# Expert weights fetched in tiles of wider rows, with groups of 512 hidden units computed in pairs

### Which function is being tuned?

```python
def swiglu(h, wg, wu, wd):
    return (jax.nn.silu(h @ wg) * (h @ wu)) @ wd

def moe(h, w_router, wg, wu, wd):
    logits = (h @ w_router).astype(jnp.float32)
    top_v, top_i = lax.top_k(logits, TOP_K)
    wts = jax.nn.softmax(top_v, axis=-1)
    gate = jnp.sum(jax.nn.one_hot(top_i, N_EXPERTS, dtype=jnp.float32) * wts[..., None], axis=-2)
    acc = jnp.zeros(h.shape, jnp.float32)
    for e in range(N_EXPERTS):
        acc = acc + gate[..., e, None] * swiglu(h, wg[e], wu[e], wd[e])
    return acc.astype(h.dtype)
```

### What was edited?

Groups of 512 hidden units are made in pairs; the seventh group stays single. For a pair, a gate or up tile has 1024 columns and half of the contraction (pieces of 4 KB), two tiles of each kind; the products of the first half stay in PSUM until the second half is added. A down tile puts two consecutive rows on one partition (pieces of 8 KB), and the turning of the hidden units picks every second column to match. Every tile is still 2 MB and there are still 21 for an expert. The two down products of a pair follow the next pair's gate and up. One semaphore now counts used tiles in the order of the ring. The scatter writes banks 6, 7, 4, 5, and VectorE adds its results after the products of both groups of the first pair.

```diff
-MOE_ORDER = [(0, 0), (1, 0)] + [x for g in range(1, NG) for x in ((0, g), (1, g), (2, g - 1))] + [(2, NG - 1)]
+GATE, UP, DOWN = range(3)
+MOE_TILES = []
+for g in range(0, NG - 1, 2):
+    MOE_TILES += [(GATE, g, 0), (GATE, g, 1), (UP, g, 0), (UP, g, 1)] + [(DOWN, d, 0) for d in (g - 2, g - 1) if g]
+MOE_TILES += [(GATE, NG - 1, 0), (UP, NG - 1, 0)] + [(DOWN, d, 0) for d in range(NG - 3, NG)]
+assert NG % 2 and len(MOE_TILES) == EXPERT_TILES
...
         def slot_view(s, shape):
+            if shape == "wide":
+                return ring[:, s, :].rearrange("p (c f) -> p c f", c=NC // 2)
             if shape == "up":
                 return ring[:, s, :].rearrange("p (c f) -> p c f", c=NC)
+            if shape == "pairs":
+                return ring[:, s, :].rearrange("p (h m) -> p h m", h=2)
             return ring[:, s, :].rearrange("p (q n) -> p q n", q=FS)
...
+        def tile_of(kind, g, half=0):
+            return MOE_TILES.index((kind, g, half))
+        def used(i, kind, g, half=0):
+            return i * EXPERT_TILES + (tile_of(kind, g, half) + 1)
+        def moe_tile(weights, j):
+            kind, g, half = MOE_TILES[j]
+            w = weights[kind]
+            if kind == DOWN:
+                return w.rearrange("(g h p r) n -> p g h (r n)", h=2, p=P, r=2)[:, g], "pairs"
+            w = w.rearrange("(c p) f -> p c f", p=P)
+            if g == NG - 1:
+                return w[:, :, g * FG:(g + 1) * FG], "up"
+            return w[:, 4 * half:4 * half + 4, g * FG:(g + 2) * FG], "wide"
...
                 if j >= NSLOT:
-                    kind, g = MOE_ORDER[j - NSLOT]
-                    sp.wait_ge((mg_ps, mgu_ps, mdn_ps)[kind], i * NG + (g + 1))
+                    sp.wait_ge(tile_used, i * EXPERT_TILES + (j - NSLOT + 1))
                 elif not isinstance(i, int) or i > 0:
-                    kind, g = MOE_ORDER[j + 2 * NSLOT]
-                    sp.wait_ge((mg_ps, mgu_ps, mdn_ps)[kind], (i - 1) * NG + (g + 1))
-                kind, g = MOE_ORDER[j]
-                src, shape = ffn_tile(*weights, 3 * g + kind)
+                    sp.wait_ge(tile_used, (i - 1) * EXPERT_TILES + (j - NSLOT + 1 + EXPERT_TILES))
+                src, shape = moe_tile(weights, j)
                 sp.dma_start(slot_view(s, shape), src).then_inc(tile_in[s], 16)
...
-            def gate_at(k):
-                q = (k + 2) % 4
+            def place(kind, odd, k):
+                q = (k + 2 * (kind == GATE) + 2 * (odd and k >= 4)) % 4
                 return slice(CT * q, CT * (q + 1)), slice(256 * (k // 4), 256 * (k // 4 + 1))
-            def up_at(k):
-                q = k % 4
-                return slice(CT * q, CT * (q + 1)), slice(256 * (k // 4), 256 * (k // 4 + 1))
-            BANK_STARTS = {2: [(kind, k) for kind in range(2) for k in range(4)],
-                           3: [(0, 0), (0, 1), (0, 2), (0, 3), (1, 4), (1, 5), (1, 2), (1, 3)]}
-            def item_up(i, first, g, nt):
-                if g == 0:
-                    pe.wait_ge(xe_sb, i * 2 + 2)
-                if g == 1:
-                    pe.wait_ge(so_added, i * NC + NC)
-                if g >= 2:
-                    pe.wait_ge(mhid, i * (2 * NG) + 2 * (g - 1))
-                elif g == 0 and not first:
-                    pe.wait_ge(mhid, i * (2 * NG))
-                wait_expert_tile(pe, i, MOE_ORDER.index((0, g)))
-                wg = slot_view(MOE_ORDER.index((0, g)) % NSLOT, "up")
-                wu = slot_view(MOE_ORDER.index((1, g)) % NSLOT, "up")
-                def quads(calls, mark=None):
+            def products(kind, g, k, c, w, start):
+                t, h = divmod(k, 2)
+                rows, at = place(kind, g % 2 == 1, k)
+                return mm(banks[rows, 2 * kind + g % 2, at], xe[:, c, CT * t:CT * (t + 1)], w[:, 256 * h:256 * (h + 1)],
+                          start=start, stop=(c == NC - 1), skip_group_check=True)
+            def pair_tile(i, kind, g, half, nt):
+                wait_expert_tile(pe, i, tile_of(kind, g, half))
+                w = slot_view(tile_of(kind, g, half) % NSLOT, "wide")
+                for c in range(4 * half, 4 * half + 4):
+                    for odd in range(2):
+                        for k in range(4):
+                            last = products(kind, g + odd, k, c, w[:, c % 4, FG * odd:FG * (odd + 1)], c == 0)
+                    if nt == 3:
+                        for odd in range(2):
+                            for k in (4, 5):
+                                last = products(kind, g + odd, k, c, w[:, c % 4, FG * odd:FG * (odd + 1)], False)
+                last.then_inc(tile_used, 1)
+            def last_group(i, g, nt):
+                wait_expert_tile(pe, i, tile_of(GATE, g))
+                wg, wu = (slot_view(tile_of(kind, g) % NSLOT, "up") for kind in (GATE, UP))
+                for c in range(NC):
+                    for k in range(4):
+                        last = products(GATE, g, k, c, wg[:, c], c == 0)
+                if nt == 2:
+                    last.then_inc(tile_used, 1)
+                wait_expert_tile(pe, i, tile_of(UP, g))
+                if nt == 3:
                     for c in range(NC):
-                        for kind, k in calls:
-                            t, h = divmod(k, 2)
-                            rows, at = (gate_at, up_at)[kind](k)
-                            last = mm(banks[rows, 2 * kind + g % 2, at], xe[:, c, CT * t:CT * (t + 1)],
-                                      (wg, wu)[kind][:, c, 256 * h:256 * (h + 1)],
-                                      start=(c == 0 and (kind, k) in BANK_STARTS[nt]), stop=(c == NC - 1),
-                                      skip_group_check=True)
-                            if c == NC - 1 and (kind, k) == mark:
-                                last.then_inc(mg_ps, 1)
-                    return last
-                quads([(0, k) for k in range(4)], mark=(0, 3) if nt == 2 else None)
-                wait_expert_tile(pe, i, MOE_ORDER.index((1, g)))
-                if nt == 3:
-                    quads([(0, 4), (0, 5), (1, 4), (1, 5)], mark=(0, 5))
-                quads([(1, k) for k in range(4)]).then_inc(mgu_ps, 1)
+                        for k in (4, 5):
+                            last = products(GATE, g, k, c, wg[:, c], False)
+                        if c == NC - 1:
+                            last.then_inc(tile_used, 1)
+                        for k in (4, 5):
+                            products(UP, g, k, c, wu[:, c], c == 0)
+                for c in range(NC):
+                    for k in range(4):
+                        last = products(UP, g, k, c, wu[:, c], c == 0 and (k >= 2 or nt == 2))
+                last.then_inc(tile_used, 1)
             def item_turn(i, first, g, nt, after):
                 pe.wait_ge(mhid, i * (2 * NG) + 2 * (g + 1))
-                if g == 0 and not first:
-                    pe.wait_ge(so_added, i * NC + 5)
+                if g < 2 and not first:
+                    pe.wait_ge(so_added, i * NC + (5 + g))
                 for f in range(2):
-                    last = tr(banks[:, 6 + g % 2, P * f:P * (f + 1)], mhn[:, g % 2, P * f:P * (f + 1)], ident)
+                    last = tr(banks[:, 6 + g % 2, P * f:P * (f + 1)], mhn[:, g % 2, f:256:2], ident)
+                third = slice(64, 128) if g % 2 else slice(0, 64)
                 for f in range(2 * (nt - 2)):
                     last = tr(banks[:, 6 + g % 2, 256 + 64 * f:256 + 64 * (f + 1)],
-                              mhn[0:64, g % 2, 256 + P * f:256 + P * (f + 1)], ident[0:64, 0:64])
+                              mhn[third, g % 2, 256 + f:512:2], ident[third, third])
...
-            OUT_BANKS = (6, 7, 1, 3)
+                last.then_inc(tile_used, 1)
+            OUT_BANKS = (6, 7, 4, 5)
...
-                for g in range(NG):
-                    item_up(i, first, g, nt)
-                    if g == 1:
-                        pe.wait_ge(G_ready, i + 1)
-                    if g == NG - 1 and not isinstance(i, int):
-                        rows_of_x(1, 3, 4)
-                        pe.wait_ge(mhid, i * (2 * NG) + 2 * NG)
-                        rows_of_x(0, 2)
-                    if g:
+                pe.wait_ge(xe_sb, i * 2 + 2)
+                if not first:
+                    pe.wait_ge(mhid, i * (2 * NG))
+                for g in range(0, NG - 1, 2):
+                    for kind in (GATE, UP):
+                        for half in range(2):
+                            pair_tile(i, kind, g, half, nt)
+                    if g == 0:
+                        if not first:
+                            scatter(i - 1, before)
+                    else:
+                        if g == 2:
+                            pe.wait_ge(so_added, i * NC + NC)
+                            pe.wait_ge(G_ready, i + 1)
+                        item_down(i, first, g - 2, nt)
                         item_down(i, first, g - 1, nt)
```

(67 more changed lines are left out.)

### What did one profiled run look like?

How to read it: one execution, slowest core, us unless ns; L and a number is a source line. 1 busy time by engine, 2 the same in 40 slices (tenths; PEclk the granted TensorE clock), 3 DMA queues, 4 the chain that set the end, 5 groups by cost and what they waited for, 6 DMA issues and landing times.

```text
span 1567.9 us, 39895 instructions
## 1 busy us (share of the span) xinstructions
PE 1485.6 (95%) x18014; PEld 993.2 (63%) x18014; DVE 326.9 (21%) x804; ACT 221.4 (14%) x558; POOL 19.6 (1%) x34
## 2 busy tenths in 40 slices
PE   6999999999999999999997999999977999999987
PEld 4887878777886557655654656656534656656544
DVE  4212122223136881300100100100100100100101
ACT  2100000001023651200111001101101001001102
POOL 1000000000000000000000000000000000000000
PEclk9999999999999999999999999999999999999998
DMA  9478654446434657799999999999999999999994
GB/s 343 158 293 320 244 198 172 169 160 209 134 116 152 172 121 268 240 383 391 391 387 393 392 382 387 389 381 384 388 379 391 392 380 368 389 391 385 387 390 149
DMA packets 213328, 475.09 MB, mean 303 GB/s; under 512 B 9568, under 2 KB 35344, under 8 KB 212895
## 3 DMA queue, kind: packets, MB, share of 16 engines
q1 hardware_dynamic: 211111, 466.83, 81.3%
q0 software_dynamic: 2048, 5.72, 1.2%
HBM read 468.64 MB, written 12.71 MB: 307 GB/s over the span
## 4 chain that ended last, share of the span: by engine, by line
PE 77%; DMA 12%; SPq 7%; DVE 3%; ACT 1%; issue 1%; DVEq 0%; ACTq 0%
PE banks L1107 25%; PE banks L693 13%; PE banks L1154 11%; PE banks L709 6%; SPq L512 6%; DMA ring<-in_w_moe_gate 5%; PE banks L756 5%; DMA ring<-in_w_moe_up 4%; PE banks L1029 2%; PE banks L837 2%; DMA ring<-in_w_moe_down 1%; PE banks L1169 1%; PE banks L674 1%; PE banks L957 1%; PE banks L608 1%; PE banks L1127 1%
## 5 line engine op out<-in xcount | busy, mean ns | idle before, releaser
L1107 PE MATMUL banks<-ring,arena 128*32 128x256 f32 x9408 | 529.2, 384 | 33.7 <-DMA ring<-in_w_moe_up 17.4
L1107 PEld LDWEIGHTS banks<-ring,arena 128*32 128x32 f32 x9408 | 305.3, 111 | 239.1 <-issue 26.7
L1154 PE MATMUL banks<-ring,arena 128*32 128x256 f32 x4704 | 266.2, 381 | 12.9 <-DMA ring<-in_w_moe_down 12.6
L1154 PEld LDWEIGHTS banks<-ring,arena 128*32 128x32 f32 x4704 | 152.4, 110 | 116.9 <-DMA ring<-in_w_moe_down 13.0
L693 PE MATMUL banks<-hT,ring 128*128 128x264 f32 x896 | 202.5, 387 | 0.6 <-DVE hT L1427 0.6
L693 PEld LDWEIGHTS banks<-hT,ring 128*128 128x128 f32 x896 | 169.2, 190 | 38.2 <-issue 5.5
L1900 DVE TENSOR_TENSOR arena<-arena,banks 64x256 f32<-64x256 f32 x56 | 23.8, 425 | 761.6 <-PE banks L1107 761.6
L709 PE MATMUL banks<-arena,ring 128*128 128x264 f32 x448 | 101.4, 387 | 0.0
L709 PEld LDWEIGHTS banks<-arena,ring 128*128 128x128 f32 x448 | 84.6, 190 | 19.2 <-issue 5.0
L1370 ACT COPY arena<-banks 128x384 f32<-128x384 f32 (+1 forms) x56 | 24.6, 439 | 460.0 <-PE banks L1129 246.8
L1385 ACT ACTIVATE arena<-banks 64x256 f32<-64x256 f32 x56 | 21.1, 376 | 309.9 <-PE banks L1107 309.9
(11 more groups left out here) (313 smaller groups left out, 912.6 us busy)
## 6 DMA issues: line engine op xcount, KB each, us to landing
ring<-in_w_moe_gate SPq DMA_DIRECT2D x56, 2048.0 KB, 20.1
ring<-in_w_moe_up SPq DMA_DIRECT2D x56, 2048.0 KB, 22.6
ring<-in_w_moe_down SPq DMA_DIRECT2D x56, 2048.0 KB, 19.8
arena<-in_cache_kv SPq DMA_DIRECT2D x64, 256.0 KB, 7.3
ring<-in_cache_kv SPq DMA_DIRECT2D x128, 128.0 KB, 2.2
ring<-in_w_ffn_gate SPq DMA_DIRECT2D x7, 2048.0 KB, 15.0
ring<-in_w_ffn_up SPq DMA_DIRECT2D x7, 2048.0 KB, 12.1
ring<-in_w_ffn_down SPq DMA_DIRECT2D x7, 2048.0 KB, 14.0
```

Of the source, the lines that this page charges most:

```text
L1107: last = mm(banks[rows, 2 * kind + g % 2, at], xe[:, c, CT * t:CT * (t + 1)], (wg, wu)[kind][:, c, 256 * h:256 * (h + 1)], start=(c == 0 a ...
L1154: last = mm(banks[CT * q:CT * (q + 1), 4 + place // 2, 256 * (place % 2):256 * (place % 2 + 1)], hidden(g, s, t), w[:, s, 256 * h:256 * (h ...
```

### How fast was the old version?

| | before |
|---|---|
| median time of 3 runs | 1570.59 us |
| lowest, highest | 1569.9, 1571.43 us |
| profiled execution, its own time | 1570.54 us |
| span of its profile | 1567.9 us |
| TensorE matmul busy | 1485.6 us (95%) |
| VectorE busy, ScalarE busy | 326.9, 221.4 us |
| read from HBM | 468.64 MB |

### Faster or slower?

New time over old: 0.9844, so faster.

| | before | changed |
|---|---|---|
| median time | 1571.01 us | 1547.65 us |
| lowest to highest | 1569.9 to 1573.32 us (4 runs) | 1542.52 to 1549.4 us (4 runs) |
| ratio, 95% interval | | 0.9844, 0.9816 to 0.9872 |

In a second measurement, beside its own runs of before, the changed kernel took 1543.75 us against 1570.47 us: 0.9833, 0.9814 to 0.9852. The change is 23 to 27 us faster. What follows reads the profile of the first, whose span is 1547.5 us.

The account below looks back on a forecast made before the run. TensorE was taken to bound three-column items and transfers two-column ones, so faster loading could return at most 44.4 us of waits. 1570.6 - 30 for waits + 2 for the scatter gave about 1542 us, 8 times in 10 between 1528 and 1567.

Parts of the forecast that it names:

- its mechanism: Expert stage: the same bytes in pieces twice as long travel at 405 GB/s, so TensorE waits less for tiles.
- the fast slice: Inside one saturated stretch of the expert stage: the 405 GB/s end of a 373 to 405 swing, read as the down tile.
- The number: Expert tiles: all travel at 405 GB/s, so a 2.097 MB tile takes 5.18 us in place of 5.43.
- 30 of 44.4: Expert stage: of TensorE's 44.4 us of tile waits, 30 us returned, counting only where two-column items' waits are filled.
- This term: Scatter: additions start behind two groups' products, about 1 us more in each of seven items, some hidden; 2 us.
- the matmul time unchanged: TensorE in the expert stage: the prediction left the matmul time unchanged.
- the sum: Whole kernel: 1570.6 - 30 + 2, about 1542 us.
- The strongest other side: Expert stage: DMA limited by bytes, rate stays 387 GB/s, coarser order adds waiting, 1579 us; slower by over 0.2%: 0.09.
- A share of 1.04: Two-column items: transfers at 385 GB/s and this share set the pace, TensorE busy 77.89 of 100 us.

### Why was the prediction right?

**The main cause.** The forecast of 1542 us was 6 us below the measured 1547.65 (2 us below the 1543.75 of the second measurement), which lay in its range; its mechanism held. The kernel is faster because the expert weights, in stretches that saturate the DMA engines, arrive at about 405 GB/s instead of 386. That comes from the length of the contiguous pieces of a transfer (gate and up 2 to 4 KB, down 4 to 8 KB): with the long pieces alone, in the old order of groups, the kernel took 1543.32 us against 1570.94; with the old pieces in the new order it took 1568.86, the time of before. The order of pairs is what makes tiles of 1024 columns usable; it has no gain of its own.

**The rate.** The prediction took 405 GB/s from the fast slice inside a saturated stretch of the kernel before (slices swung between 373 and 405), and guessed that it was a down tile with its 4 KB pieces. Two of the three stretches after show 406 and 402; the third, at a DMA share of 1.00, shows 391. The number was right, the guess half right. The packets of the kernel before tell it, in the fast slice (1149.6 to 1155 us), in a stretch of down pieces only (1187.4 to 1191 us) and in one of gate and up pieces only (1198.2 to 1201.8 us):

```profile
DMA packets 813, 2.19 MB, mean 405 GB/s; under 512 B 16, under 2 KB 16, under 8 KB 813
DMA packets 356, 1.45 MB, mean 403 GB/s; under 512 B 2, under 2 KB 2, under 8 KB 356
DMA packets 684, 1.39 MB, mean 387 GB/s; under 512 B 4, under 2 KB 4, under 8 KB 684
```

A packet has 4.1 KB on average in the second line and 2.0 KB in the third, so 4 KB pieces did travel faster, 403 GB/s against 387. In the fast slice it has 2.7 KB: that was a mixture, and it was luck that its rate was also that of 4 KB pieces alone. With only the down tiles in 8 KB and gate and up in 2 KB pieces the rate was 387 to 391.

**What the rate is worth.** The prediction said that faster loading can return no more than TensorE's waits for tiles, 44.4 us, and took 30 of them. The waits fell to 14.0 us, by 30.4. That the share of the saving that counts came out so close is partly luck: 30 of 44.4 was a judgement. It was gained where the items have two columns (before, all the waits lie in or just behind such items, from 813 to 862, 1126 to 1205 and 1501 to 1535 us); in a three-column item TensorE was busy for the whole stretch before, and for 118.11 of 119 us after. From 1193 us to the end of the changed kernel there is no wait for a tile any more, so a still faster transfer would find only the 14.0 us before it. The last tile wait of the two kernels, with the products behind it (in brackets the wait ahead), before and then after:

```profile
1534.89 5.35 PE L1107 MATMUL banks<-ring,arena 128*32 128x256 f32 x64 [2.04 <-DMA ring<-in_w_moe_up]
```
```profile
1193.32 20.98 PE L1109 MATMUL banks<-ring,arena 128*32 128x256 f32 x384 [1.54 <-DMA ring<-in_w_moe_gate]
```

**What the new order costs.** This term was too small. The prediction had 2 us for the scatter (the products that put the results of the item before back in place), because VectorE's additions start behind two groups' products, and left the matmul time unchanged. TensorE's wait for VectorE at the scatter grew by 3.5 us (0.9 to 4.4, seven items), and the scatter's own products by 3.0 us (26.8 to 29.8). The 16 products of a scatter ran in one go before; now the wait stands between the first 8 and the last 8, as in this item, before and then after:

```profile
868.78 3.83 PE L1169 MATMUL banks<-arena 64*128 64x264 f32 x16
```
```profile
879.27 2.04 PE L1198 MATMUL banks<-arena 64*128 64x264 f32 x8
882.20 2.42 PE L1198 MATMUL banks<-arena 64*128 64x264 f32 x8 [0.89 <-DVE xT L1941]
```

Behind this wait, and behind the one at 1217 us, the granted clock was 0.50, the lower level, for 6.7 us each (3.2 us each in the profile of the second measurement); around these two scatters it was 1.00 before. The line of the first:

```profile
883.80:890.50 6.70, 6.70 (x46) 3.07 (x49) 2.33 (x9) 0.96 (x2) 0.00 (x0) 0.50 1.03 414
```

The turning was not in the sum at all. These groups of TensorE's work in the expert stage (busy us, mean ns) are the gate and up products, the down products, the scatter and the two forms of turning, before and then after:

```profile
L1107 PE MATMUL banks<-ring,arena 128*32 128x256 f32 x9408 | 529.2, 384 | 33.7 <-DMA ring<-in_w_moe_up 17.4 <-DMA ring<-in_w_moe_gate 14.4 <-DVE xT L1892 0.9
L1154 PE MATMUL banks<-ring,arena 128*32 128x256 f32 x4704 | 266.2, 381 | 12.9 <-DMA ring<-in_w_moe_down 12.6 <-ACT arena L1370 0.3
L1169 PE MATMUL banks<-arena 96*128 96x264 f32 (+1 forms) x112 | 26.8, 391 | 0.0
L1127 PE MATMUL banks<-cst,arena 128*128 128x128 f32 x112 | 24.2, 298 | 1.3 <-DVE arena L1902 1.3
L1129 PE MATMUL banks<-cst,arena 64*128 64x64 f32 x70 | 11.8, 248 | 0.0
```
```profile
L1109 PE MATMUL banks<-ring,arena 128*32 128x256 f32 x9408 | 522.9, 383 | 10.9 <-DMA ring<-in_w_moe_gate 4.9 <-DMA ring<-in_w_moe_up 4.3 <-ACT arena L1401 0.8
L1183 PE MATMUL banks<-ring,arena 128*32 128x256 f32 x4704 | 260.5, 379 | 5.1 <-DMA ring<-in_w_moe_down 4.8 <-ACT arena L1413 0.3
L1198 PE MATMUL banks<-arena 96*128 96x264 f32 (+1 forms) x112 | 29.8, 410 | 4.4 <-DVE xT L1941 4.4
L1155 PE MATMUL banks<-cst,arena 128*128 128x128 f32 x112 | 26.4, 329 | 1.5 <-DVE arena L1952 1.5
L1158 PE MATMUL banks<-cst,arena 64*128 64x64 f32 x70 | 15.9, 309 | 0.0
```

Reading every second column of the hidden units adds 2.2 + 4.1 = 6.3 us of TensorE; with neighbouring columns in the same kernel the load of a turned block went from 206 back to 140 ns, and the two groups from 26.4 and 15.9 back to 22.9 and 11.8 us. The Trainium skill, "SBUF — State Buffer", in a note under its section on the DMA port swizzle, says that a stride of up to four float32 elements is free, because of lines of 16 bytes. The trace does not agree for this load.

**The sum.** The view of stretches, summed over the expert stage (length, then TensorE's busy time, the others, and means), before and then after:

```profile
sum 923.00, PE 866.08 PEld 518.16 DVE 97.30 ACT 103.62 POOL 6.97; mean PE 108.26 PEld 64.77 DVE 12.16 ACT 12.95 POOL 0.87
```
```profile
sum 899.00, PE 867.69 PEld 527.30 DVE 95.90 ACT 100.27 POOL 6.97; mean PE 108.46 PEld 65.91 DVE 11.99 ACT 12.53 POOL 0.87
```

TensorE's idle time fell from 56.9 to 31.3 us, by 25.6: 30.4 us of waits for tiles less, 3.5 us for the scatter more, 1.3 us of the rest more. Its busy time rose by 1.6 us only. The groups above don't add up to that, since moments in which two groups overlap count in both. Counted from the trace so that each moment belongs only to the product that began first, turning took 6.6 us more, the scatter 3.1 more and the rest 0.3 more, while the products on the expert tiles took 8.4 less (525.9 to 520.6 gate and up, 259.0 to 255.9 down). The prediction had none of these; that they nearly cancelled, so that the matmul time it left unchanged did stay, is luck. The products get shorter mostly with the long pieces (by the same count 7.4 us less with these in the old order, 1.8 us less with the new order and the old pieces); why was not tried by itself.

The term that was mis-sized is therefore the scatter's: 2 us said, 3.5 of waiting and about 3 of its own products measured. Of the 6 us by which the forecast was low, 4.3 lie ahead of the expert stage, in code that was not changed. Whether the turning's 6.3 us lie on the path is not settled: with neighbouring columns the kernel took 1542.04 us beside 1547.65, and 1544.48 beside 1543.75 the other time.

**The strongest other side**, that the engines are limited by bytes, with the rate staying at 387 GB/s, did not happen. A share of 1.04 of the DMA engines looked like such a limit; it fell to 1.02 while the rate rose. Busy engines are not engines at their best rate: the same bytes in 149,841 packets instead of 213,328 took them less time (on the main queue 79.2% of 1547.5 us against 81.3% of 1567.9).

### What carries over to other kernels?

Where transfers saturate the DMA engines, look at how long a contiguous piece is before taking the rate as the limit: here doubling pieces of 2 and 4 KB raised it by about 5%. Price the gain by the waits that it can fill, 44.4 us here, and not by bytes over rate. And price the new layout where it is consumed: a read at a step of two made the turning of each group dearer, though it was only the index that changed.

### What did the runs show of the hardware?

**Pieces of 2 KB are not yet at the full rate.** The table under "Specifications" in "DMA: Bandwidth & Descriptors" of the Trainium skill gives 512 B as the least transfer for line rate. The runs show 383 to 390 GB/s with pieces of 2 and 4 KB, 387 to 391 where only the down tiles have 8 KB, and with 4 and 8 KB 402 to 406 in most saturated stretches (397 in one with the old order, 391 in one at a DMA share of 1.00). In the trace of the changed kernel a packet keeps its DMA engine busy for 87 ns at 2 KB, 162 ns at 4 KB and 313 ns at 8 KB (medians from 700 to 1450 us). That is as if each piece cost some 12 ns beside 75 ns for every 2 KB, an estimate from these three numbers; whether the 12 ns arise in the engine or in the memory behind it was not tried. The same page of the Trainium skill, under "Where 436 GB/s comes from", gives about 358 GB/s as one core's half of what a memory stack can deliver, and 435 as the ceiling of the ports that the engines write through; this core, with no other core at work, read at 406, between the two.

**A wait can cost more than itself.** In the kernel before, TensorE waited 3.82 us for an up tile, and the granted clock of the stretch behind it was 0.50, which is the lower level, 1.2 GHz; the next 64 products took 5.16 us, where the same number at 1.00 took 3.66. Waits of 1.0 to 1.7 us in the same item were followed by 3.66 as well. The stretch just behind the wait, and TensorE's work around it:

```profile
1139.80:1142.40 2.60, 2.57 (x26) 1.20 (x30) 0.00 (x0) 0.00 (x0) 0.00 (x0) 0.50 1.03 396
```
```profile
1132.35 3.66 PE L1107 MATMUL banks<-ring,arena 128*32 128x256 f32 x64 [1.00 <-DMA ring<-in_w_moe_gate]
1139.83 5.16 PE L1107 MATMUL banks<-ring,arena 128*32 128x256 f32 x64 [3.82 <-DMA ring<-in_w_moe_up]
```

**Unchanged code moved by several us from one execution to the next.** The experts' first product stood at 645.0 us before and at 649.3 and 646.0 us in the two profiles of the changed kernel, though the code ahead of it is the same. The granted clock from 570 to 600 us was 0.94 before, 0.89 in the first of the two and 1.00 in the second; from 625 to 640 us it was 0.91 in the first and 1.00 in the others. A difference of 4 us between two profiles of this kernel is no finding.
